# The second half's normed x is turned by one transposing transfer a tile

## What was changed

For the second half, SyncE issues one transposing transfer of 128x2048 bfloat16 a tile, from xns to the tile's 128 columns in all 16 blocks of XT, after VectorE's scaling. TensorE's transposes and the two copies of each tile are gone, and with them the waits on a_xt and v_xt in the second half. The square of tile t+1, which writes xns, now waits for the arrival of transfer t (l_xt), as do the q tiles, and the load of bq waits for all eight. The load of x three tiles ahead is issued behind the transfer. A wait on v_xn stands before the one use of the third y buffer in the first half. The squares, the scaling and the order of the output products stay.

```diff
--- before.py
+++ after.py
@@ -99,11 +99,8 @@
             out.append(("NORM", 1))
         if k in P1_AT:
             t = P1_AT[k]
-            out.append(("XT", t))
             if t < 8:
                 out.append(("NORM", t + 1))
-            if t < 6:
-                out.append(("XLD", t + 3))
             if t == 8:
                 out.append(("BQ",))
         k += 1
@@ -287,7 +284,7 @@
         l_q = [sem("l_q%d" % i) for i in range(4)]
         l_pt = [sem("l_pt%d" % i) for i in range(2)]
         l_scr = [sem("l_scr%d" % i) for i in range(2)]
-        l_rs, l_cp = sem("l_rs"), sem("l_cp")
+        l_rs, l_cp, l_xt = sem("l_rs"), sem("l_cp"), sem("l_xt")
         l_out = [sem("l_out%d" % i) for i in range(3)]
         l_outq = [sem("l_outq%d" % i) for i in range(4)]
 
@@ -358,10 +355,10 @@
                 for k in range(16):
                     if k == 0:
                         e.wait_ge(l_kvw[0], 16 * (s + 1))
+                    if s == 0 and k == 0:
                         e.wait_ge(a_xt, i + 1)
-                    if k == 8:
-                        if s == 0:
-                            e.wait_ge(l_kvw[1], 16)
+                    if s == 0 and k == 8:
+                        e.wait_ge(l_kvw[1], 16)
                         e.wait_ge(v_xt, i + 1)
                     mm = e.matmul(out=bank[b][:, 0:256], lhsT=XT[s][:, k, c0:c0 + 128], rhs=KVW[:, k, :],
                                   start=(k == 0), stop=(k == 15))
@@ -376,9 +373,11 @@
 
             def q_tile(s, g, j, b):
                 c0 = xcol(s, j)
-                i = j - 1 if s == 0 else 8 + j
-                e.wait_ge(a_xt, i + 1)
-                e.wait_ge(v_xt, i + 1)
+                if s == 0:
+                    e.wait_ge(a_xt, j)
+                    e.wait_ge(v_xt, j)
+                else:
+                    e.wait_ge(l_xt, 16 * j)
                 for k in range(16):
                     if g == 0:
                         mm = e.matmul(out=bank[b].rearrange("p (h n) -> p h n", h=2), lhsT=XT[s][:, k, c0:c0 + 128],
@@ -662,11 +661,6 @@
                                 mm = e.matmul(out=bank[b], lhsT=MIX[:, k, j * 128:(j + 1) * 128], rhs=rhs[:, k, :],
                                               start=(k == 0), stop=(k == 15))
                             mm.then_inc(m_y, 1)
-                    elif st[0] == "XT":
-                        i = 8 + st[1]
-                        e.wait_ge(v_xn, i + 1)
-                        bs = [next_bank("xa", i, a_xt, i + 1), next_bank("xb", i, v_xt, i + 1)]
-                        xt_tile(xns[1][0], bs, i)
 
             for s in range(NSUP):
                 if s == 0:
@@ -685,10 +679,10 @@
                 s, slot, landed = x_place(i)
                 sm = smp[(i if s == 0 else i - 9) % 4]
                 e.wait_ge(l_x[slot], landed)
-                if s == 1:
-                    e.wait_ge(m_xt, 2 * i)
                 if i == 9:
                     e.wait_ge(m_gc, 16)
+                if i > 9:
+                    e.wait_ge(l_xt, 16 * (i - 9))
                 e.activation(out=junk if s == 0 else xns[1][0], in_=xs[s][slot], func=AF.Square,
                              accum_out=sm[:, 0:1]).then_inc(a_ss, 1)
                 e.wait_ge(a_ss, i + 1)
@@ -875,8 +869,6 @@
                         e.activation(out=sm[:, 1:2], in_=sm[:, 0:1], func=AF.Sqrt, scale=1.0 / D, bias=RMS_EPS).then_inc(a_yr, 1)
                     elif st[0] == "NORM":
                         sum_squares(8 + st[1])
-                    elif st[0] == "XT":
-                        xt_copy(1, st[1], 8 + st[1])
                     elif st[0] == "LAST":
                         sm = smb[2 + st[1] % 2]
                         for n in range(4):
@@ -1175,6 +1167,8 @@
                 stored = STORES[b] * s + Y_OF[s][:j].count(b)
                 if stored > 0:
                     e.wait_ge(l_out[b], 16 * stored)
+                if s == 0 and b == 2:
+                    e.wait_ge(v_xn, 17)
                 e.tensor_tensor(out=yf[b][:, n * 512:(n + 1) * 512], in0=bank[bank_of["y", i]],
                                 in1=bout[:, n * 512:(n + 1) * 512], op=ALU.add)._wait_ge(m_y, i + 1).then_inc(v_y, 1)
 
@@ -1457,12 +1449,14 @@
                     r_in = s * SUP + HALO + 7 * 128
                     e.dma_start(out=xr7, in_=x_ext[r_in:r_in + 128, :]).then_inc(l_xr, 16)
                 for st in out_steps(s):
-                    if st[0] == "XLD":
+                    if st[0] == "NORM":
                         t = st[1]
-                        e.wait_ge(v_xn, 8 + t - 3 + 1)
-                        x_load(8 + t, t)
+                        e.wait_ge(v_xn, 8 + t + 1)
+                        e.dma_start(out=XT[1][:, :, (t - 1) * 128:t * 128], in_=xns[1][0], transpose=True).then_inc(l_xt, 16)
+                        if t < 6:
+                            x_load(8 + t + 3, t + 3)
                     elif st[0] == "BQ":
-                        e.wait_ge(m_xt, 34)
+                        e.wait_ge(l_xt, 128)
                         e.dma_start(out=bq[1], in_=bqkv_d[:, 0:1024]).then_inc(l_bq, 16)
                     elif st[0] == "LAST":
                         j = st[1]
```

## What the kernel has to compute

```python
h = rms_norm(x, pre_norm_g)                        # x is 16384 x 2048
p = h @ w_in + b_in                                # 2048 -> 5376
q, k, v, g_attn, glu_val, glu_gate, g_conv = split(p)
q, k = partial_rope(q), partial_rope(k)            # 16 query heads, 2 kv heads, 64 wide
attn = sliding_window_attention(q, k, v, sinks) * silu(g_attn)      # window 128
conv = (silu(layer_norm(causal_depthwise_conv(glu_val * sigmoid(glu_gate), 31))) @ w_pw + b_pw) * silu(g_conv)
y = concat([attn, conv]) @ w_out + b_out
out = x + rms_norm(y, post_norm_g)
```

## Where the time went without the edit

| what | before |
|---|---|
| time, median of 3 runs | 1056.24 us (1052.81 to 1058.79) |
| time of the profiled execution | 1054.94 us |
| its span, slowest core (6) | 1053.3 us |
| spans of the eight cores | 1039.7 to 1053.3 us |
| TensorE (PE) busy | 1006.6 us, 96% |
| VectorE (DVE) busy | 540.2 us, 51% |
| ScalarE (ACT) busy | 383.4 us, 36% |
| GpSimd (POOL) busy | 219.0 us, 21% |
| q1, transfers issued by SyncE | 74.85 MB, 29.2% of 16 DMA engines |
| q0, transfers issued by GpSimd | 80.74 MB, 45.2% |
| matmuls of line 662, both halves | 1024, 222.6 us busy |

### One profiled run, no edit

The page is one execution under the profiler, slowest core; times in us unless marked ns, Lnnn a source line. Parts: engine busy times, 40 slices in busy tenths (PEclk is TensorE's granted clock), DMA queues, the critical chain, the costliest instruction groups (busy, mean ns, idle before and its releaser), DMA issues.

```text
span 1053.3 us, 17882 instructions; the slowest of 8 cores (1039.7 to 1053.3 us)
## 1 busy us (share of the span) xinstructions
PE 1006.6 (96%) x6682; PEld 533.0 (51%) x6682; DVE 540.2 (51%) x921; ACT 383.4 (36%) x999; POOL 219.0 (21%) x216
## 2 busy tenths in 40 slices
PE   4999999999998999999999999999999999999996
PEld 2785445555554444445444744455555544444443
DVE  5475203667677294266535640046786729433334
ACT  4440113554554362055311212255554635302112
POOL 1170000344455200000000000013554450000000
PEclk9999999999999999999999999999999999999999
DMA  8998645699999979978499413386889976994434
GB/s 221 239 165 122 100 80 84 148 181 179 208 162 191 187 148 159 213 200 201 97 149 174 83 21 70 70 192 152 173 183 198 216 157 160 179 168 69 74 70 108
DMA packets 68405, 156.73 MB, mean 149 GB/s; under 512 B 45681, under 2 KB 46065, under 8 KB 57969
## 3 DMA queue, kind: packets, MB, share of 16 engines
q0 software_dynamic: 8928, 80.74, 45.2%
q1 hardware_dynamic: 59394, 74.85, 29.2%
HBM read 188.99 MB, written 36.83 MB: 214 GB/s over the span
## 4 chain that ended last, share of the span: by engine, by line
PE 70%; DMA 11%; issue 6%; DVE 5%; POOL 4%; ACT 3%; SPq 0%; DVEq 0%; ACTq 0%; POOLq 0%
PE psum L662 18%; PE psum L582 11%; PE psum L494 10%; PE psum L511 5%; PE psum L387 5%; PE psum L516 5%; DMA arena<-arena 4%; DMA arena<-x_ext 4%; PE psum L633 3%; DMA arena<-w_out 3%; PE psum L528 2%; PE psum L366 2%; PE psum L447 2%; PE psum L384 2%; POOL arena L1282 2%
## 5 line engine op out<-in xcount | busy, mean ns | idle before, releaser
L662 PE MATMUL psum<-arena 128*128 128x512 bf16 x1024 | 222.6, 379 | 0.0
L662 PEld LDWEIGHTS psum<-arena 128*128 128x128 bf16 x1024 | 99.9, 98 | 118.9
L511 PE MATMUL psum<-arena 128*128 128x352 bf16 (+1 forms) x768 | 121.0, 311 | 0.0
L516 PE MATMUL psum<-arena 128*128 128x352 bf16 (+1 forms) x768 | 120.7, 310 | 0.0
L582 PE MATMUL psum<-arena 128*128 128x512 bf16 x512 | 113.2, 383 | 0.0
L494 PE MATMUL psum<-arena 128*128 128x512 bf16 x512 | 111.0, 379 | 0.0
L781 ACT ACTIVATE arena<-psum,arena 128x128 f32<-128x128 f32 x256 | 91.1, 380 | 34.4 <-DVE arena L1062 34.3
L1054 DVE COPY_PREDICATED psum<-arena,psum 128x1024 f32<-128x1024 uint16 x32 | 38.7, 1209 | 109.8 <-PE psum L545 109.8
L516 PEld LDWEIGHTS psum<-arena 128*128 128x128 bf16 x768 | 75.2, 98 | 37.7
L511 PEld LDWEIGHTS psum<-arena 128*128 128x128 bf16 x768 | 72.5, 98 | 41.4 <-issue 6.7
L1282 POOL TENSOR_TENSOR arena<-arena 128x1024 bf16<-128x1024 f32 x32 | 60.9, 1903 | 123.2 <-DVE arena L1070 123.2
(11 more groups left out here) (132 smaller groups left out, 1253.1 us busy)
## 6 DMA issues: line engine op xcount, KB each, us to landing
arena<-w_in POOLq DMA_DIRECT2D x12, 2048.0 KB, 16.5
arena<-x_ext SPq DMA_DIRECT2D x18, 1024.0 KB, 11.5
arena<-w_in POOLq DMA_DIRECT2D x15, 1024.0 KB, 11.1
out<-arena POOLq DMA_DIRECT2D x15, 1024.0 KB, 8.0
arena<-w_out POOLq DMA_DIRECT2D x6, 2048.0 KB, 21.4
scr<-arena SPq DMA_DIRECT2D x16, 264.0 KB, 4.4
arena<-scr SPq DMA_DIRECT2D x16, 264.0 KB, 3.9
arena<-scr SPq DMA_DIRECT2D x16, 263.8 KB, 4.8
```

The source lines that it names most:

```text
L511: mm = e.matmul(out=bank[bv][:, 0:n], lhsT=wbuf[:, k, o:o + 128], rhs=XT[s][:, k, st:st + n], start=(k == 0), stop=(k == 15))
L516: mm = e.matmul(out=bank[bg][:, 0:n], lhsT=wbuf[:, k, o + 128:o + 256], rhs=XT[s][:, k, st:st + n], start=(k == 0), stop=(k == 15))
L662: mm = e.matmul(out=bank[b], lhsT=MIX[:, k, j * 128:(j + 1) * 128], rhs=rhs[:, k, :], start=(k == 0), stop=(k == 15))
```

## Measured

New time over old: 1.0517, so slower.

| kernel | median | kernel before, same runs | ratio, 95% interval |
|---|---|---|---|
| changed | 1108.88 us (1107.94 to 1112.76) | 1057.51 us | 1.0517 (1.0491 to 1.0542) |

The change makes the kernel 51 us slower, 5.2% by the ratio. The spans of the cores are 1092.1 to 1107.1 us, against 1039.7 to 1053.3 us before, so the loss is on all eight.

The account below looks back on a forecast made before the run. The prediction took TensorE to bound the stage: 10 us gained there, against a single-buffer chain made late by landings of 7 to 7.5 us, 6 to 9 us lost net, so 1064 us, range 1044 to 1085 us.

Parts of the forecast that it names:

- What bounds the stage, and the gain: First half's output projection: TensorE bounds it; removing its transposes and the waits around them gains 10 us if nothing else moves.
- The chain with one buffer: Square, scaling, landing per tile: period about 5.6 + L us; a landing L over 3.5 us makes the chain late.
- no change: Start of q at 515 + 6L us: full gain for L = 4.4, none for L = 6, 12 us late for 8.
- the priced path: Late chain delays GpSimd's issue of the q weights and so the first q product: 6 to 9 us lost net.
- a similar limit: Bias row, waiting for the last transfer: claimed to limit the landing L much as the q weights do; no separate size.
- twice the data: Landing L taken as 7 to 7.5 us, from half-size transfers' 3.0 us at least and 8.5 us median.
- The way to the other side: Output stage: landings of 4 to 5 us, PSUM banks absorb the rest, 10 us gained, 1046 us; faster by over 0.5%: 0.32.

## Review

### Why the prediction was wrong in size and right in direction by another path

**The main cause.** The changed kernel took 1108.88 us, 51 us more than before, where 6 to 9 us more had been predicted. The eighth transfer of normed x, 512 KB in 2048 packets of 256 bytes, was in flight together with loads of weights and stores of y in packets of 8 and 16 KB. The DMA engines gave both queues equal turns (751 packets of each in 43 us). The transfer landed 77.7 us after its issue, and for 64 us of that the engines were busy with 1116 packets of the other queue; the seven transfers before it took 4.3 to 8.2 us. The load of the bias row waits for it, VectorE's first q step for the bias row, and TensorE stood for 54.06 us.

That this holds without turning was measured with all transposing transfers replaced by plain copies of the same bytes. In that form the kernel before took 1047.75 us (the base), and the changed kernel, with its tiles in the same 256-byte pieces, 1086.85 us. With the same bytes in 4096-byte pieces, next to the same loads, the last transfer landed in 11.2 us instead of 58.7 and the kernel took 1055.59 us, so 31 of those 39 us go with the number of pieces. With the weight loads held back until the eighth had landed it took 1061.73 us.

**What bounds the stage, and the gain: right.** The prediction gave TensorE's transposes and the waits around them 10 us. In the changed kernel 448 output matmuls run in 96.86 us without a gap. At that pace the 512 take 110.7 us, so that 10.3 us of the 121.0 of before are no longer there.

**The chain with one buffer: right in form, and its landing too long.** The prediction made one link 5.6 + L us, for a landing of L, took L as 7 to 7.5 us, and let the chain delay the issue of the q weights and with it the first q product, by 6 to 9 us. The first seven landings had a median of 6.0 us, and the scalings came every (525.89 - 448.45)/7 = 11.1 us, against 9.1 us before. For L = 6 the same sum puts the issue of the q weights 455 + 6 x (5.6 + 6) + 4 - 430.4 = 98.2 us after the first output product (at 455 us the kernel before had its first tile normed, at 430.4 us it began its output products); it came 525.56 - 426.58 = 99.0 us after it. The weights took 22.6 us more, where 22 had been estimated. The sum says "no change" for L = 6, and the first q product came 121.6 us after the first output product, against 121.0 before: 6.4 us of waiting for weights and 4.0 us for PSUM banks ate the 10 us that were gained. So the path on which the prediction put its loss cost nothing net.

The direction came out right by the bias row, and that is luck as far as the priced path goes. With plain copies the changed kernel lost 7.8 us in 4096-byte pieces, 14.0 us with the weight loads held, and 12.4 us with the eighth tile turned by TensorE. These lie near the predicted 6 to 9 us by other ways: later waits for the weights of q, k and v in the first two, and in the third a wait of TensorE of 19.9 us for the eighth scaling, which no kernel with eight transfers has.

**The step that failed.** "The bias row, which waits for the last transfer, gives a similar limit", with one L for all eight transfers. The last one had another: 77.7 us in place of 7 to 7.5. The prediction had named the weight loads and put their issue a few microseconds from the eighth transfer, but counted them only as something that the q products wait for, and not as traffic beside the transfer that the bias row waits for. It also took the time of a transfer from its bytes ("twice the data"), though the landings it read, 3.0 to 14.2 us for half a tile, already spread widely. What had to be counted was packets, 128 for each engine, and the large packets of the other queue that pass between them: about 70 for each engine in that time, at 0.82 x 77.8/70 = 0.91 us each.

**The way to the other side: did not come about.** It asked for landings of 4 to 5 us. Three of the eight landed in 4.3 to 4.5 us, all three with no packet of the other queue beside them; four others, with 78 to 128 such packets beside them, took 6.0 to 8.2 us.

**The clock: small.** While TensorE stood, its granted clock fell from 1.00 to about half, that is from 2.4 to 1.2 GHz; columns are the stretch, busy time and count by engine, granted clock, DMA share and GB/s, in the changed kernel:

```profile
560.00:612.00 52.00, 0.00 (x0) 0.00 (x0) 1.80 (x7) 0.00 (x0) 0.56 (x1) 0.51 0.93 109
612.00:660.00 48.00, 47.74 (x315) 29.11 (x316) 26.42 (x111) 9.93 (x26) 0.54 (x1) 0.96 0.22 45
```

In the 48 us after the stall it is back at 0.96 on average. The first 32 q matmuls, behind a wait of 6.4 us, ran at a granted clock of 0.70 and took 2.9 us more than before. The slow clock follows the waits and doesn't cause them.

**What stays open.** The change cost 51.4 us, and with plain copies 39.1 us. The other 12 us come with turning. From 577 to 606 us, with the load of the k and v weights, the two queues of the changed kernel and then those of its form with plain copies were (packets, MB, share of the 16 engines' time):

```profile
q0 software_dynamic: 208, 1.48, 54.6%
q1 hardware_dynamic: 1268, 0.32, 44.9%
```

```profile
q0 software_dynamic: 195, 1.34, 22.0%
q1 hardware_dynamic: 1507, 0.96, 12.4%
```

The small packets took 0.449 x 16 x 29 / 1268 = 0.16 us each on q1 with turning, and 0.04 us in the plain form (its q1 holds the bias rows too). Few of them make up that mean: half of the turned packets took 0.02 us or less, but 235 took over 0.2 us and make up 184 of 206 us, and one 8 KB packet of the other queue took 12.4 us. Before 577 us no small packet of either form took over 0.04 us. So turning packets were slower at the end of that transfer, with the k and v weight load beside them. Why wasn't tested, nor was any single part undone in a kernel with turning transfers. In the plain form it also stays open how much of the 58.7 us is due to the weight loads and how much to the stores of y, which the hold and the order of GpSimd's steps delayed together; three stores of 1024 KB in 8 KB packets would be 384 of the 1136 packets, an estimate from their sizes.

### What to carry to other kernels

Price a transfer by the packets that each DMA engine gets of it, and by the number and size of the packets in the other queues at that time, not by its bytes: here the same 512 KB in 256-byte packets took 4.1 us at best and 58.7 us next to packets of 8 and 16 KB, and turned 4.3 and 77.7 us. Ask which small transfer stands before a barrier of the program (here the bias row, behind the last tile), and keep large loads from being issued just ahead of it; that has its own price, and no form of this change that was measured was faster than its base. When work moves from TensorE to a transfer, what TensorE saves (here 10 us) has to be set against the latency on each link of a chain with a single buffer.

### What the runs showed of the hardware that was not expected

- Two queues of one core shared the DMA engines packet by packet, not by bytes: 751 to 751 in the changed kernel (97.1% to 3.3% of the time), 778 to 777 with plain copies.
- The issue of a transposing transfer on SyncE lasted 1.9 us at best, 3.9 us in the median and 50.06 us for the one that came behind the weight loads, while the plain transfer of the same pieces was issued in 0.6 us. SyncE's queue is held for that time: behind an issue of 6.01 us from 460.77 us, its next transfer was issued at 466.84 us.
- A tile of 512 KB in 256-byte pieces landed in 4.3 us turned and 4.1 us plain, in 4096-byte pieces in 2.9 us, each at best: alone, the small pieces cost little.
